# Norm weight folded into the row scale, and input parts split straight from PSUM

### What does this kernel compute?

```python
def rms_norm(x, g):
    xf = x * lax.rsqrt(jnp.mean(x * x, axis=-1, keepdims=True) + EPS)
    return xf * g

memn = rms_norm(mem, mem_norm_g)          # mem: 256 x 1024
xn = rms_norm(x, norm1_g[l])              # x: 512 x 1024
u = xn @ w_in[l]                          # w_in: 1024 x 3072
kv = memn @ w_mem_kv[l]                   # w_mem_kv: 1024 x 1024
```

### What was edited?

The norm's weight comes in as one row. TensorE spreads it over 128 partitions with a matmul against ones, into PSUM banks that are free then; VectorE applies it and the row scale in one operation, in two halves of 512 columns. After the turn, ScalarE makes the high part from PSUM and VectorE subtracts it from PSUM, so the full-precision turned copy is gone. The bank of a half is free when its low part is made. GpSimd's two weight subtractions go to VectorE. The first entries of the plan are reordered.

```diff
-        plan = [('rs', 0), ('rs', 1), ('rt', 0), ('rs', 2), ('rt', 1), ('rs', 3), ('split_x', 0), ('rt', 2), ('split_x', 1),
-                ('rt', 3), ('split_x', 2), ('split_w', 0), ('split_x', 3), ('split_w', 1),
+        plan = [('rs', 0), ('rs', 1), ('rt', 0), ('rs', 2), ('split_x', 0), ('rt', 1), ('rs', 3), ('split_x', 1), ('rt', 2),
+                ('split_x', 2), ('rt', 3), ('split_w', 0), ('split_x', 3), ('split_w', 1),
                 ('tile', 'lx', 0), ('split_w', 2), ('par', 0), ('rs', TB), ('tile', 'lx', 1), ('split_w', 3), ('conv', 0),
                 ('rs', TB + 1), ('rt', TB), ('tile', 'lx', 2), ('split_w', 4), ('conv', 1), ('split_x', TB),
                 ('rt', TB + 1), ('tile', 'lx', 3), ('split_w', 5), ('conv', 2), ('split_x', TB + 1),
...
@@ GpSimd @@
-                if k[0] == 'split_w' and k[1] < 2:
-                    raw, u = lru_weights(k[1])
-                    pool.wait_ge(lw_hi_ready, k[1] + 1)
-                    pool.tensor_tensor(lw[:, 1, u, :, :], raw, lw[:, 0, u, :, :], ALU.subtract).then_inc(lw_lo_ready, 1)
@@ ScalarE @@
                 if k[0] == 'split_x':
                     n = k[1]
-                    o = in_order[n] * P
-                    act_e.wait_ge(in_feat, 2 * (n + 1))
-                    for dst, k0, nk in input_high(n):
-                        ins = act_e.activation(dst, act[:, k0:k0 + nk, o:o + P], ACT.Copy)
-                    ins.then_inc(xh_ready, 1)
+                    for h in range(2):
+                        act_e.wait_ge(pt_done, PT[('in', n, h)] + 1)
+                        act_e.activation(input_high(n, h), turned(n, h), ACT.Copy).then_inc(xh_ready, 1)
@@ TensorE @@
+            def spread_gain(g, banks):
+
+                pe.wait_ge(*((s_g1, 16) if g == 0 else (s_par, 16 * 10)))
+                for h in range(2):
+                    last = pe.matmul(banks[h][:, :], ones[0:1, :], gain_rows[:, g, h, :], start=True, stop=True)
+                last.then_inc(gain_ready, 1)
+
             pe.wait_ge(consts, 1)
+            spread_gain(0, gain_1)
             for k in plan:
+                if k == ('rs', TB):
+                    spread_gain(1, gain_m)
                 if k[0] == 'rt':
                     row_turn(k[1])
@@ VectorE @@
-                dve.tensor_scalar(xs[:, n % 2, :], src, st_in[:, 1, n:n + 1], None, ALU.mult).then_inc(in_scaled, 1)
-            def row_features(n):
-                rb = in_order[n]
...
-                for h in range(2):
-                    k = ('in', n, h)
-                    dve.wait_ge(pt_done, PT[k] + 1)
-                    gained(act[:, 4 * h:4 * h + 4, rb * P:(rb + 1) * P], k, 1 if rb >= MB else 0, h).then_inc(in_feat, 1)
+                if n in (0, TB):
+                    dve.wait_ge(gain_ready, 1 + n // TB)
+                for h in range(2):
+                    o = slice(h * 512, (h + 1) * 512)
+                    ins = dve.scalar_tensor_tensor(xs[:, n % 2, o], src[:, o], st_in[:, 1, n:n + 1], (gain_1 if n < TB else gain_m)[h][:, :],
+                                                   ALU.mult, ALU.mult)
+                ins.then_inc(in_scaled, 1)
...
                 if k[0] == 'split_x':
                     n = k[1]
                     o = in_order[n] * P
-                    dve.wait_ge(xh_ready, n + 1)
-                    for hi, k0, nk in input_high(n):
-                        ins = dve.tensor_tensor(act_lo[:, k0:k0 + nk, o:o + P], act[:, k0:k0 + nk, o:o + P], hi, ALU.subtract)
-                    ins.then_inc(xl_ready, 1)
+                    for h in range(2):
+                        dve.wait_ge(xh_ready, 2 * n + h + 1)
+                        dve.tensor_tensor(act_lo[:, 4 * h:4 * h + 4, o:o + P], turned(n, h), input_high(n, h), ALU.subtract).then_inc(in_feat, 1)
...
-                if k[0] == 'split_w' and k[1] >= 2:
+                if k[0] == 'split_w':
                     raw, u = lru_weights(k[1])
-                    if k[1] == 2:
-                        dve.wait_ge(lw_lo_ready, 2)
                     dve.wait_ge(lw_hi_ready, k[1] + 1)
                     dve.tensor_tensor(lw[:, 1, u, :, :], raw, lw[:, 0, u, :, :], ALU.subtract).then_inc(lw_lo_ready, 1)
...
-                if k[0] == 'rt':
-                    row_features(k[1])
```

More of the change, by code:

```diff
@@ L249, in build @@
         cols = sb("cols", [P, P])
-        gain_in = sb("gain_in", [P, 3, KT])
+        gain_in = sb("gain_in", [P, KT])
         lam4 = sb("lam4", [P, 4, QK_DIM])
@@ L296, in build @@
         cnt = sb("cnt", [P, 16])
-        act = act_t.rearrange("p (k n) -> p k n", k=KT)
+        gain_rows = ra[0:1, :, :].rearrange("p (g h) s -> p g h s", g=2)
+        gain_1, gain_m = po, ps
         third = act_t.rearrange("p (c n) -> p c n", c=3)
@@ L327, in build @@
         down_in = [sem(f"down_in{j}") for j in range(RING)]
-        xh_ready, xl_ready, lw_hi_ready, lw_lo_ready = (sem(n) for n in ("xh_ready", "xl_ready", "lw_hi_ready", "lw_lo_ready"))
+        xh_ready, gain_ready, lw_hi_ready, lw_lo_ready = (sem(n) for n in ("xh_ready", "gain_ready", "lw_hi_ready", "lw_lo_ready"))
         chunk_hi_ready, chunk_lo_ready, quarter_used = sem("chunk_hi_ready"), sem("chunk_lo_ready"), sem("quarter_used")
@@ L430, in chunk_hi, with input_high, turned @@
             return v_hi if name == 'v' else in_hi
-        def input_high(n):
+        def input_high(n, h):
             rb = in_order[n]
             if rb < MB:
-                return [(mem_hi[:, :, rb * P:(rb + 1) * P], 0, KT)]
-            o = (rb - MB) * P
-            return [(tok_hi[h][:, :, o:o + P], h * KT // 2, KT // 2) for h in range(2)]
+                return mem_hi[:, 4 * h:4 * h + 4, rb * P:(rb + 1) * P]
+            return tok_hi[h][:, :, (rb - MB) * P:(rb - MB + 1) * P]
+        def turned(n, h):
+            return pt[PT[('in', n, h)] % 2][:, :].rearrange("p (k t) -> p k t", k=4)
         def lru_weights(i):
@@ L475, in _ @@
                 if b == 0:
-                    sync.dma_start(gain_in[:, 1, :], a['norm1_g'][0].rearrange("(p k) -> p k", k=KT)).then_inc(s_g1, 16)
+                    sync.dma_start(gain_rows[:, 0, :, :], a['norm1_g'].rearrange("o (h s) -> o h s", h=2)).then_inc(s_g1, 16)
             sync.dma_start(chunk('lx'), w_in_v[:, :, 0:512]).then_inc(chunk_in[0], 16)
@@ L491, in _ @@
             sync.dma_start(mem_sb, a['mem'][0].rearrange("(t p) d -> p t d", p=P)).then_inc(s_mem, 16)
-            sync.dma_start(gain_in[:, 0, :], a['mem_norm_g'].rearrange("(p k) -> p k", k=KT)).then_inc(s_par, 16)
-            sync.dma_start(gain_in[:, 2, :], a['norm2_g'][0].rearrange("(p k) -> p k", k=KT)).then_inc(s_par, 16)
+            sync.dma_start(gain_rows[:, 1, :, :], a['mem_norm_g'].rearrange("(o h s) -> o h s", o=1, h=2)).then_inc(s_par, 16)
+            sync.dma_start(gain_in[:, :], a['norm2_g'][0].rearrange("(p k) -> p k", k=KT)).then_inc(s_par, 16)
             sync.dma_start(wr_g[:, :, :], a['w_router_group'][0].rearrange("(p k) g -> p k g", k=KT)).then_inc(s_par, 16)
@@ L584, in _ @@
             link(pool.memset(half_neg[:, :], -0.5))
+            link(pool.memset(ones[:, :], 1.0))
             link(pool.memset(ident[:, :], 0.0))
@@ L599, in more_constants @@
                         pool.dma_start(gates_w[64 * h:64 * h + 64, g, :, 64 * h:64 * h + 64], v[h]).then_inc(s_gw, 16)
-                link(pool.memset(ones[:, :], 1.0))
                 link(pool.memset(cmask[:, :], 0.0))
@@ L953, in project @@
                 elif k in lru_tiles:
-                    pe.wait_ge(xl_ready, TB)
+                    pe.wait_ge(in_feat, 2 * TB)
                     pe.wait_ge(lw_lo_ready, lru_tiles.index(k) + 1)
@@ L962, in project @@
                 else:
-                    pe.wait_ge(xl_ready, TB + MB)
+                    pe.wait_ge(in_feat, 2 * (TB + MB))
                     t = slice(k[1] * P, (k[1] + 1) * P)
@@ L1222, in scale_in, with gained @@
                     dve.wait_ge(pt_done, PT[('in', n - 2, 1)] + 1)
-                dve.tensor_scalar(xs[:, n % 2, :], src, st_in[:, 1, n:n + 1], None, ALU.mult).then_inc(in_scaled, 1)
-            def gained(dst, k, which, h):
-                return dve.tensor_tensor(dst, pt[PT[k] % 2][:, :].rearrange("p (k t) -> p k t", k=4),
-                                         gain_in[:, which, 4 * h:4 * h + 4].unsqueeze(2).to_broadcast([P, 4, P]), ALU.mult)
-            def row_features(n):
-                rb = in_order[n]
[L1232 to L1235, removed]
-                for h in range(2):
-                    k = ('in', n, h)
-                    dve.wait_ge(pt_done, PT[k] + 1)
-                    gained(act[:, 4 * h:4 * h + 4, rb * P:(rb + 1) * P], k, 1 if rb >= MB else 0, h).then_inc(in_feat, 1)
+                if n in (0, TB):
[5 more added lines that the diff above has]
+                ins.then_inc(in_scaled, 1)
+            def gained(dst, k, h):
+                return dve.tensor_tensor(dst, pt[PT[k] % 2][:, :].rearrange("p (k t) -> p k t", k=4),
```

(5 more changed lines are left out.)

### Where does the old version spend its time?

How to read it: one execution, slowest core, us unless ns; L and a number is a source line. 1 busy time by engine, 2 the same in 40 slices (tenths; PEclk the granted TensorE clock), 3 DMA queues, 4 the chain that set the end, 5 groups by cost and what they waited for, 6 DMA issues and landing times.

```text
span 657.6 us, 7109 instructions
## 1 busy us (share of the span) xinstructions
PE 559.0 (85%) x2511; PEld 334.7 (51%) x2511; DVE 283.3 (43%) x654; ACT 167.0 (25%) x328; POOL 102.1 (16%) x152
## 2 busy tenths in 40 slices
PE   3499999889999999999898769999998897797820
PEld 2378777667777754454454553444443333342300
DVE  4658643882535354576764732223222222211105
ACT  5243556553536231222311200011100000000000
POOL 2610022242121000100101020311221111110000
PEclk9999999799999999999989858999998899798985
DMA  8803250330301543000006993999999999999619
GB/s 306 294 12 129 70 187 0 129 128 1 128 2 34 222 177 143 1 32 1 0 33 272 388 393 145 419 418 420 419 417 421 420 418 420 419 422 418 271 52 353
DMA packets 33894, 146.87 MB, mean 223 GB/s; under 512 B 6235, under 2 KB 6398, under 8 KB 21566
## 3 DMA queue, kind: packets, MB, share of 16 engines
q1 hardware_dynamic: 28542, 135.60, 51.8%
q0 software_dynamic: 4736, 8.66, 3.5%
q10 hardware_dynamic: 576, 2.10, 0.8%
HBM read 142.15 MB, written 12.58 MB: 235 GB/s over the span
## 4 chain that ended last, share of the span: by engine, by line
PE 20%; SPq 17%; DMA 9%; issue 3%; DVE 2%; ACT 1%; POOLq 0%; POOL 0%; ACTq 0%; DVEq 0%
SPq L504 11%; PE pa L1162 8%; SPq L507 5%; DMA ring<-in_w_expert_up 4%; PE pa L977 4%; PE po L1187 3%; DMA ring<-y_scratch 2%; DMA xn_scratch<-act_t 1%; PE pt L1151 1%; DMA work<-xn_scratch,idx 1%; PE ps L1141 1%; PE ps L1047 1%; PE pt L927 1%; PE po L1033 1%; SPq L567 1%
## 5 line engine op out<-in xcount | busy, mean ns | idle before, releaser
L1162 PE MATMUL pa<-upper,work 128*64 128x512 f32 x176 | 87.7, 656 | 19.6 <-DMA act_t<-in_w_expert_up 10.0
L977 PE MATMUL pa<-ring,upper 128*128 128x512 f32 x192 | 88.6, 606 | 0.0
L1162 PE MATMUL pa<-ring,work 128*64 128x512 f32 x256 | 84.7, 624 | 3.0 <-DMA ring<-in_w_expert_up 3.0
L1162 PEld LDWEIGHTS pa<-upper,work 128*64 128x64 f32 x176 | 25.9, 151 | 76.9 <-issue 75.1
L1583 DVE SCALAR_TENSOR_TENSOR memq<-memq,gw,pa 128x256 f32<-128x256 f32 x16 | 7.7, 480 | 130.8 <-ACT memq L891 130.8
L977 PE MATMUL pa<-ring_r 128*128 128x512 f32 x160 | 63.5, 397 | 0.0
L977 PE MATMUL pa<-x_sb_r,ring_r 128*128 128x512 f32 x128 | 53.9, 421 | 3.2 <-DVE ring_r L1489 3.2
L977 PEld LDWEIGHTS pa<-ring,upper 128*128 128x128 f32 x192 | 35.4, 194 | 40.0 <-issue 40.0
L977 PE MATMUL pa<-x_sb_r,act_t_r 128*128 128x512 f32 x128 | 51.0, 399 | 0.0
L977 PE MATMUL pa<-ring_r,memq_r 128*128 128x512 f32 x128 | 42.1, 406 | 7.7 <-DVE act_t_r L1483 7.7
L891 ACT ACTIVATE memq<-pa 128x256 f32<-128x256 f32 x16 | 6.1, 383 | 150.5 <-PE pa L1162 150.5
(11 more groups left out here) (216 smaller groups left out, 937.4 us busy)
## 6 DMA issues: line engine op xcount, KB each, us to landing
ring<-in_w_expert_down SPq DMA_DIRECT2D x16, 1024.0 KB, 26.0
ring<-in_w_expert_gate SPq DMA_DIRECT2D x16, 1024.0 KB, 23.2
ring<-in_w_expert_up SPq DMA_DIRECT2D x16, 1024.0 KB, 26.2
ring<-in_w_in SPq DMA_DIRECT2D x6, 2048.0 KB, 8.7
upper<-in_w_expert_gate SPq DMA_DIRECT2D x11, 1024.0 KB, 23.8
upper<-in_w_expert_up SPq DMA_DIRECT2D x11, 1024.0 KB, 26.2
upper<-in_w_expert_down SPq DMA_DIRECT2D x11, 1024.0 KB, 26.6
ring<-in_w_out SPq DMA_DIRECT2D x3, 2048.0 KB, 8.7
```

The costliest lines, as they stand in the source:

```text
L977: last = pe.matmul(dst[:, :], x, y, start=(i == 0), stop=(i == len(pairs) - 1))
L1162: last = pe.matmul(pa[u][half, :].rearrange("p (w f) -> p w f", w=2), x_t[:, u, k, half], expert_gu(2 * p + s)[:, :, k, :], start=(k == 0) ...
```

### How fast was the old version?

| what | value |
|---|---|
| median of 3 runs | 661.21 us (660.57 to 662.63) |
| profiled execution | 659.43 us, span 657.6 us |
| TensorE busy | 559.0 us, 85% of the span |
| VectorE busy | 283.3 us, 43% |
| ScalarE busy | 167.0 us, 25% |
| GpSimd busy | 102.1 us, 16% |
| TensorE matmuls, 31.1 to 34.7 us | 16 in 3.6 us |
| TensorE busy, 60 to 120 us | 57.84 of 60 us |
| TensorE busy, 120 to 360 us | 223.82 of 240 us |
| DMA share, 360 to 657 us | 0.91, at 370 GB/s |

### What happened to the run time?

Slower: a run takes 1.0% more time than it did.

The changed kernel took 667.90 us (median of 4, 666.97 to 668.14) against 660.89 us (median of 4, 660.06 to 662.63) for the kernel before. The ratio is 1.0105, with a 95% interval of 1.0082 to 1.0128: slower by 7.0 us. The profiled execution of the changed kernel took 667.92 us, with a span of 666.1 us, so the spans of the two profiles differ by 8.5 us; the profiled execution of before was 1.5 us under its median.

What follows compares the result with a forecast made beforehand. TensorE was taken to set the pace: it waits for four token blocks, then runs projections almost without a gap. 661.2 - 2.5 + 1.1 + 5.8 + 2 = 667.6 us, less slack 667.0; range 662 to 669.5.

Steps and rivals of the forecast that it cites:

- The front gains 2.5 us: Before the first projection: without GpSimd's overlapping weight subtractions it starts at about 24.2 instead of 26.68 us, gaining 2.5 us.
- closed circle of turn, scale and split: Token blocks at the front: held PSUM halves tie turn 1.95, scale 1.3 and split 1.3 us together for middle blocks.
- The second spread of a norm weight: Gain for the memory rows: two full-precision matmuls on TensorE, at most 0.6 us each, 1.1 us lost.
- A wait of 5.8 us: Second memory block: its turn moves from 47.61 to about 53.2 us; the projection behind it loses 5.8 us.
- the slow pace: TensorE after 6 us of idleness: 11 matmuls in 4.5 us, against 0.23 us each, costing 2 us more.
- slack: End of the sum: a little taken off 667.6 us, giving 667.0 us.
- The strongest way to the other side: Front reaches 20.5 us through better ScalarE and VectorE overlap, idle stretch half as long: 658 us; faster by over 0.3%: 0.08.

### Why the prediction held, and where it was off

**The main cause.** The kernel became slower because the turn of the second memory block has to wait for a PSUM bank. The change frees the bank of a turned half only when its low part is made. On VectorE the low part of the first memory block stands behind a weight split and a convolution that can't begin before projection lx 2 is over, since ScalarE's copies for them come after lx 2. TensorE was idle for 6.41 us there, against 0.72 us before, and ran the next 5.2 us at a granted clock of 0.50. With that one split, ScalarE's high part and VectorE's low part, moved ahead of lx 2 in the order of work, and all the rest of the change kept, the kernel took 661.25 us in place of 667.90; 6.6 of the 7.0 us are this wait and what hangs on it. With the split moved only ahead of the convolution it took 664.38 us.

**The forecast and its terms.** It was 667.0 us, with a range of 662 to 669.5; 667.9 was measured. Term by term:

- *The front gains 2.5 us, since VectorE's low parts no longer run beside GpSimd's weight subtractions; the closed circle of turn, scale and split limits the gain.* The first projection came at 23.99 us, 24.2 was forecast, 26.68 was the start before: a gain of 2.7 us. The two parts of the step were put together, and the runs separate them. With GpSimd's two subtractions given to VectorE and nothing else changed, the projection started at 23.75 us, and the kernel took 657.48 us. On top of that, the folded weight and the reading from PSUM brought nothing there: the changed kernel starts 0.24 us later. They save VectorE passes, but the turns wait 2.26 us for low parts, twice.
- *The second spread of a norm weight costs 1.1 us on TensorE, two matmuls at 0.6 us at most.* This term was mis-sized. It measured 1.9 us. The trace has four records for these two matmuls, 1.98 us in all, since each full-precision matmul leaves two. The page of before could have told: its group of full-precision matmuls has 192 records where the plan has 96 such matmuls (3 groups, 4 blocks, 2 halves, 4 slices), so the 0.6 us there are the mean of one record, and a matmul has two.
- *A wait of 5.8 us before the second memory block's turn, whose bank is freed by a low part that stands behind a weight split and a convolution on VectorE.* That is what the trace shows. The idle time rose by 5.7 us. (The forecast's own starts, 53.2 less 47.61, give 5.6.) The turn started at 53.97 us; 53.2 was forecast from the starts of the kernel before, and nearly all of the difference is the 0.7 us by which the changed kernel was already late at that point.
- *After the wait the matmuls run at the slow pace: 2 us.* From the start of the turn to the end of lx 3, the projection behind it, the changed kernel needed 9.07 us, and 6.74 us before and also with the wait taken away: 2.3 us. The granted clock was 0.50, which is 1.2 GHz, from 54.0 to 59.2 us.
- *Missing from the sum: the clock fell once more,* to 0.54 between 35.0 and 38.7 us in the middle of projection lx 1. From the start of lx 1 to the next turn the changed kernel needed 7.23 us (33.81 to 41.04) and the one before 5.58 us (34.80 to 40.38), so this cost 1.65 us. It is the one step of the mechanism that the forecast didn't have. Why the clock fell there is open.

**The sum.** The measured terms give -2.7 + 1.9 + 1.65 + 5.7 + 2.3 = 8.85 us, where the traces stand apart by 8.7 us at 63 us and by 8.5 us at the end. The medians differ by 7.0 us. The forecast summed 6.4 us, which is 2.45 us less: 1.65 for the clock in lx 1, 0.8 for the spread, 0.3 for the slow pace, less 0.2 at the front and 0.1 in the wait. It took off another 0.6 us for slack, and no slack was found: nothing between 63 us and the end gave the loss back. With the terms as the traces measured them its sum would have been 661.2 + 8.85 = 670.05 us, above its range. That it still came within 1 us of the measured median is in part luck, since the medians stand 1.5 us closer together than the two profiled executions; and its rise of 5.8 us started from 661.2 us, where 7.0 us from 660.89 was measured.

**The strongest way to the other side** was a front that reaches 20.5 us and an idle stretch half as long, for 658 us. The front came to 23.99 us: a turn waits for the split of the block ahead and the row scale for the turn, 2.26 and 1.60 us in the trace. An idle stretch half as long does exist, 3.58 us with the split ahead of the convolution, and even that kernel was at 664.38 us.

**What was only argued.** With the split ahead of lx 2 the kernel should still be behind the one before by -2.7 + 1.9 + 1.65 for front, spread and clock, and 0.65 for a wait of 1.37 instead of 0.72 us: 1.5 us. Its trace stands 1.3 us behind at the end of lx 3 (55.64 against 54.35), but its median only 0.4 us (661.25 against 660.83), with an interval of the ratio of 0.9989 to 1.0024, that holds both.

### What carries over to other kernels?

When a copy out of PSUM is taken away and its readers read PSUM themselves, the bank stays taken until the last of them, so look up in every engine's queue what stands ahead of that last reader, for each use of the bank and not only for those whose order was mended: here the token blocks had their splits moved up in the plan, the memory blocks did not, and 6.6 us hung on it. When a change has several parts, time the cheapest alone: moving GpSimd's two subtractions took 3.4 us off the kernel, and with the rest of the change it was 7.0 us slower. Before a record's mean is used as a price, compare the number of records with the number of instructions in the code.

### What did the runs show of the hardware?

- VectorE's subtractions with both inputs in SBUF took up to 2.82 us beside GpSimd's subtractions, and 0.68 us without them, with the transfers at 293 GB/s instead of 340; GpSimd's took 2.36 and 2.70 us. The Trainium skill, "SBUF — State Buffer", section "Who interferes with whom", has it that a VectorE instruction with two SBUF inputs contends with a GpSimd instruction that reads SBUF, and that one with at most one SBUF input, outside the 2-port modes, does not. The trace agrees with the first half. For the second it has only small cases: in the changed kernel a VectorE subtraction from PSUM (one SBUF input) took its usual 0.69 us at 19.67 us, while GpSimd began a read of 128x64 elements (0.40 us) at 20.11; none ran beside a large read of GpSimd.
- TensorE's granted clock was 0.50 after 6.41 us of idleness and 0.52 from 51 to 54 us behind 3.58 us of it; after 1.37 us it was 1.00. The Trainium skill, "TensorE: Matmul & The Clock Gate", section "What's actually happening", names the two levels, 1.2 and 2.4 GHz, the lower one for an idle engine, and these stretches agree.
- The clock also fell in a stretch without idleness. In the changed kernel TensorE had run lx 0 at the fast pace from 28.4 us, then four records that read one row (1x512) in 1.98 us, then 1.2 us of lx 1, and fell to 0.54 at 35 us. With the first memory block's split moved ahead of lx 2, the same happened (0.51 from 35.0 to 38.5 us). With it moved ahead of the convolution the same instructions ran up to there and the clock stayed at 1.00; but lx 0 started at 24.20 us instead of 23.99 and took the fast pace only at 29.9 us. What tells these apart is open. The three kernels without the one-row matmuls before lx 1 did not have the fall in lx 1; that these matmuls are needed for it is not shown.
- The pace and the recorded clock part at the start: lx 0 begins in every kernel timed here with matmuls 0.42 us apart, then 0.23 us, while the granted clock reads 1.00 all through (in the kernel before, 11 matmuls in 4.5 us at a clock of 1.00). How long the slow pace lasts there differs: 5.7 us with the split ahead of the convolution (24.20 to 29.88), 4.4 us in the changed kernel (23.99 to 28.39).
